# A hybrid decoder layer on eight cores: cached keys stored from SBUF, gates by Tanh, smaller bias-table scratch, one exponential per batch, and K/V stores issued by ScalarE

## What was changed

The bias table is kept in 16 shifted replicas, written by one transfer from SBUF, and a head's table is loaded in 8 strips of 16 partitions. Keys of the cached sequences are loaded as float32 by SyncE into two buffers, cast to bfloat16 by GpSimd, and stored from the float32 buffer to the new cache; the memory-to-memory copies leave out those key rows, come in smaller pieces, seven to a head, with the rest at the output stage. Sigmoid and the heads' SiLU are made from Tanh with half the argument, and a VectorE operation multiplies (1 + tanh) with the bank; the factor one half goes into constants. The scores of all 2048 rows of a batch get one exponential. ScalarE issues the stores of new K and V rows, and the fence that waits for them stands later. The output stage starts with three row blocks instead of two, and takes banks in pairs as they come free.

```diff
     kvs_d = dt_out("kvs", [4, 2048, 3072])
-    gs_d = nc.dram_tensor("gscr", [12, 128, GP], F32).ap()
-    gs0_d = nc.dram_tensor("gscr0", [12, GP], F32).ap()
+    gs_d = nc.dram_tensor("gscr", [12, 16, GP], F32).ap()
...
     place[0] = o_Hc
-    kb = [tile(f"kb{i}", 1536, BF16) for i in range(3)]
-    vb = [tile(f"vb{i}", 1536, BF16) for i in range(5)]
-    kts = [tile(f"kts{i}", 1536, BF16).rearrange("p (h k) -> p h k", h=12) for i in range(2)]
-    pts = [tile(f"pts{i}", 240, BF16) for i in range(2)]
+    kf32 = [tile(f"kf32_{i}", 1536) for i in range(2)]
+    kb = [tile(f"kb{i}", 1536, BF16) for i in range(2)]
+    vb = [tile(f"vb{i}", 1536, BF16) for i in range(3)]
+    kts = [tile("kts0", 1536, BF16).rearrange("p (h k) -> p h k", h=12)]
+    pts = [tile(f"pts{i}", 384, BF16) for i in range(2)]
     rds = tile("rds", 48)
     oss = tile("oss", 48)
+    kts.append(tile("kts1", 1536, BF16, at=o_w4).rearrange("p (h k) -> p h k", h=12))
...
-        s = add("gs", v_g=st.t.v_g, done0=d_gs.next(), done=d_gs.next())
+        s = add("gs", v_g=st.t.v_g, done=d_gs.next())
...
-    bg = [(b, r0, nr) for b in range(4) for (r0, nr) in [(128 * q, 128) for q in range(15)] + [(1920, 112), (2032, 12)]]
+    bg = []
+    for b in range(4):
+        vs = [(b, "v", r0, nr) for (r0, nr) in [(128 * q, 128) for q in range(15)] + [(1920, 112), (2032, 12)]]
+        ks = [(b, "k", r0, 16) for r0 in range(0, 1536, 256)]
+        for n_, x in enumerate(vs):
+            bg.append(x)
+            if n_ % 3 == 1:
+                bg.append(ks.pop(0))
...
-            s = add("T", hd=hd, i=i, load=d_Tt[i].next(), gs=st.gs, Tfree=B.Tt)
+            s = add("T", hd=hd, i=i, load=[d_Tt[i].next() for _ in range(8)][-1], gs=st.gs, Tfree=B.Tt)
...
-                s.need = bank(b, s.out)
-                D.sg = s.out
+                s.sg = D.sg = v_ev.next()
+                s.need = bank(b, s.sg)
...
+    def s_kload(b, ct):
         def f():
-            s = add("cload", what=what, b=b, ct=ct, hT_free=hT_read[0])
-            s.i, s.need = (kr if what == 0 else vr).next()
-            s.load = (d_kb if what == 0 else d_vb)[s.i].next()
-            TL[(what, b, ct)] = s
+            s = add("kload", b=b, ct=ct, hT_free=hT_read[0])
+            s.i, s.need = fr.next()
+            s.load = d_kf[s.i].next()
+            s.j, s.kb_free = kr.next()
+            s.k = p_kb.next()
+            s.store = [d_ko[s.i].next() for _ in range(2 if ct == 0 else 1)][-1]
+            fr.freed[s.i] = (s.k, s.store)
+            TL[(0, b, ct)] = s
         return f
...
+    def s_vload(b, ct):
         def f():
-            kl, vl = TL[(0, b, ct)], TL[(1, b, ct)]
-            s = add("ctile", b=b, ct=ct, i=kl.i, load=kl.load, vi=vl.i, v=vl.load, hT_free=hT_read[0], g=[])
+            s = add("vload", b=b, ct=ct, hT_free=hT_read[0])
+            s.i, s.need = vr.next()
+            s.load = d_vb[s.i].next()
+            TL[(1, b, ct)] = s
+        return f
+
...
+            s = add("ctile", kl=kl, j=kl.j, k=kl.k, hT_free=hT_read[0], w4=w4_free, g=[])
...
-            kr.freed[s.i] = (g.pe,)
-            TL[(b, ct)] = s
+            kr.freed[s.j] = (g.pe,)
+            TL[(2, b, ct)] = s
...
-    def s_score(q, b, li, ct):
+    def s_score(b, ct):
         def f():
...
+            c = TL[(2, b, ct)] if ct < 7 else None
+            s = add("cscore", b=b, ct=ct, c=c, need=sc.free + bank_free[4], new=[a_ev.now(), v_ev.now(), v_ksm.now()])
+            bank_free[4] = ()
...
-    def s_exp(q):
+    def s_exp(b):
...
+            s = add("cexp", b=b, ss=sc.ss, hT_free=hT_read[0])
...
+            s.bias = [v_sps.next() for _ in range(2)][-1]
+            s.pts = [a_pts.next() for _ in range(2)][-1]
+            sc.free = (s.pts,)
+            TL[(3, b)] = s
...
+    def s_pv(b, ct):
...
+            e_ = TL[(3, b)]
+            v = TL[(1, b, ct)] if ct < 7 else None
+            s = add("cpv", b=b, ct=ct, pi=e_.pi, pts=e_.pts, v=v, need=bank_free[5] if ct == 0 else ())
...
-    order_ = [(q, li, b, ct) for q, (b, cts, new) in enumerate(chunks) for li, ct in enumerate(cts)]
...
     seq = []
...
+    for b in range(5):
+        for ct in range(7):
+            if b < 4:
+                seq.append(("k", b, ct))
+            if b > 0:
+                seq.append(("p", b - 1, ct))
+            if b < 4 and (b, ct) != (0, 0):
+                seq.append(("s", *((b, ct - 1) if ct else (b - 1, 6))) if ct else None)
+        if b < 4:
+            seq.append(("s", b, 6))
+            seq.append(("s", b, 7))
+        if b > 0:
+            seq.append(("p", b - 1, 7))
+        if b < 4:
+            seq.append(("e", b, None))
+    seq = [x for x in seq if x is not None]
...
             tables()
+        if it == 6:
+            table_rows()
...
-    table_rows()
...
-        weave(ps, prev, 5)
+        weave(ps, prev, 7)
...
+    wring = Ring(4)
+    w4_free = wfree[4]
...
-    fA = fence(a_ev, a_vb, a_kst, v_ev, v_vb, v_kst, v_ksm, pe_kvt, pe_vb, pe_s, pe_nd, v_mix, v_s, a_P, *d_kv, *d_ks)
+    fA = fence(a_ev, a_vb, v_ev, v_vb, pe_kvt, pe_vb, pe_s, pe_nd, v_mix, v_s, a_P)
     conv1 = c_proj(0) + [c_Dg(0)] + c_proj(1)
-    weave(conv1, prev + fins, 2)
-    fB = fence(a_acc, v_acc, v_rec, v_mix, pe_nd, pe_s, v_s, a_P)
+    weave(conv1, prev + fins)
+    fB = fence(a_kst, v_kst, v_ksm, *d_kv, *d_ks, a_acc, v_acc, v_rec, v_mix, pe_nd, pe_s, v_s, a_P)
...
+        side2.insert(20 + 22 * q, wo_job(0, q))
...
-    weave(conv2[:n1], side2[:last_load + 1], len(bg))
+    weave(conv2[:n1], side2[:last_load + 1])
...
+    pairs = [0, 1, 2, 3]
...
         s = add("omm", tt=tt, half=half, rows=128 if tt < 8 else 16, mixr=(v_mix.now(),) if tt < 8 else (v_mix.now(), v_fin.now()), fence=fT)
-        s.b = [4 * (tt % 2) + 2 * half + n for n in range(2)]
+        q = pairs.pop(0)
+        s.b = [2 * q, 2 * q + 1]
+        OT[tt].b[half] = q
...
-        if 0 < tt and tt + 1 < 9:
-            o_load(tt + 1)
+        if tt + 2 < 9:
+            o_load(tt + 2)
...
+    OT[2] = Step("o", b={})
     o_mm(0, 0)
     o_mm(1, 0)
+    o_mm(2, 0)
+    o2 = OT[2]
+    copy_some(len(bg))
     o_mm(0, 1)
     o_fin(0)
+    OT[2].b, OT[2].s4 = o2.b, o2.s4
     o_mm(1, 1)
     o_fin(1)
-    for tt in range(2, 9):
+    o_mm(2, 1)
+    o_fin(2)
+    for tt in range(3, 9):
         o_mm(tt, 0)
         o_mm(tt, 1)
         o_fin(tt)
...
-                b, r0, nr = s.at
-                h.dma_start(out=kvs_d[b, r0:r0 + nr, :], in_=ckv_d[b, 4 + r0:4 + r0 + nr, :]).then_inc(s.done[0], 16)
+                b, part, r0, nr = s.at
+                if part == "v":
+                    h.dma_start(out=kvs_d[b, r0:r0 + nr, 1536:3072], in_=ckv_d[b, 4 + r0:4 + r0 + nr, 1536:3072]).then_inc(s.done[0], 16)
+                else:
+                    rows = [[16 * 3072, 16], [3072, 12], [1, 1536]]
+                    h.dma_start(out=bass.AP(kvs_d.tensor, (b * 2048 + r0) * 3072, rows),
+                                in_=bass.AP(ckv_d.tensor, (b * 2048 + r0 + 4) * 3072, rows)).then_inc(s.done[0], 16)
             elif s.kind == "gs":
                 e.wait_ge(s.v_g)
-                h.dma_start(out=gs0_d, in_=gfull[0:12].rearrange("p a b -> p (a b)")).then_inc(s.done0[0], 16)
-                e.wait_ge(s.done0)
-                h.dma_start(out=bass.AP(gs_d.tensor, 0, [[GP, 128], [128 * GP, 12], [1, GP]]),
-                            in_=bass.AP(gs0_d.tensor, 0, [[0, 128], [GP, 12], [1, GP]])).then_inc(s.done[0], 16)
+                h.dma_start(out=gs_d, in_=gfull[0:12].rearrange("p a b -> p (a b)").unsqueeze(1).broadcast_to([12, 16, GP])).then_inc(s.done[0], 16)
...
-                h.dma_start(out=Tt[s.i], in_=bass.AP(gs_d.tensor, s.hd * 128 * GP + 127, [[GP - 1, 128], [383, 3], [1, 256]])).then_inc(s.load[0], 16)
-            elif s.kind == "kvout":
-                e.wait_ge(s.out)
-                h.dma_start(out=kvo_d[s.idx, :, 512 * s.half:512 * s.half + 512], in_=kst[s.ki].rearrange("p t d -> p (t d)")).then_inc(s.store[0], 16)
-                if s.half == 1:
-                    e.wait_ge(s.ksm)
-                    h.dma_start(out=bass.AP(kvs_d.tensor, 2044 * 3072 + 128 * s.idx, [[2048 * 3072, 4], [3072, 4], [1, 128]]),
-                                in_=ksm[s.mi][0:16, :]).then_inc(s.store2[0], 16)
+                for a in range(8):
+                    h.dma_start(out=Tt[s.i][16 * a:16 * a + 16], in_=bass.AP(gs_d.tensor, s.hd * 16 * GP + 127 - 16 * a, [[GP - 1, 16], [383, 3], [1, 256]])).then_inc(s.load[0], 16)
...
+            elif s.kind == "kload":
+                rows = [[16 * 3072, 32], [3072, 4]] if s.ct < 3 else [[3072, 128]]
+                r0 = s.b * 2048 + (512 * s.ct if s.ct < 3 else 1536 + 128 * (s.ct - 3))
+                e.wait_ge(s.hT_free)
+                e.wait_all(s.need)
+                h.dma_start(out=kf32[s.i], in_=bass.AP(ckv_d.tensor, r0 * 3072, rows + [[1, 1536]])).then_inc(s.load[0], 16)
+            elif s.kind == "ctile":
+                s = s.kl
```

(168 more changed lines are left out.)

58 lines of the change are left out of this document (16 added, 42 removed).

## The computation

```python
h = rms_norm(x, norm_pre)
z = h @ w_in                                   # [q | k | v | gate_attn | conv_a | conv_b | gate_conv]
att = attend(q, k, v)                          # patterns (128,1), (512,4), (2048,16), bias by distance
u = c_a * sigmoid(c_b)
c = depthwise_causal_conv(concat(conv_prefix, u), conv_dw_w, conv_dw_b)
c = silu(layer_norm(c)) @ conv_pw_w + conv_pw_b
mix = concat(att * silu(g_att), c * silu(g_conv))
y = x + rms_norm(mix @ w_out, norm_post)
# for the sequences with a cache: rows rows - kk*dilation of [cache ; new], and
new_kv_sample = concat(cache_kv, new_kv)[:, 4:]
```

## Baseline

| what | value |
|---|---|
| time, median of 3 runs (lowest to highest) | 1435.32 us (1432.7 to 1436.66) |
| the profiled execution, its time | 1428.7 us |
| its span on the slowest core | 1427.1 us |
| TensorE busy, whole span | 1182.4 us (83%) |
| VectorE, ScalarE, GpSimd busy | 603.8, 401.5, 117.4 us |
| heads, 270 to 870 us: TensorE busy, granted clock, DMA share | 551.0 us, 0.95, 0.98 |
| 870 to 960 us | 59.9 us, 0.79, 0.79 |
| 960 to 1040 us | 67.5 us, 0.87, 0.48 |
| 1040 to 1130 us | 56.4 us, 0.78, 1.03 |
| 1130 to 1230 us | 71.0 us, 0.79, 0.61 |
| 1230 to 1300 us | 53.1 us, 0.87, 0.94 |
| output, 1300 to 1427 us | 113.4 us, 0.94, 0.34 |
| chain: replication of the bias table in memory, from 82.90 us | 74.60 us |
| copies of the cache on SyncE's queue | 60 of 1536 KB, 4 of 1344, 4 of 144 |
| key loads | 28 of 384 KB in bfloat16, the first at 888.4 us, the last at 1262.2 us |

### Profiler output for the unedited kernel

The page is one execution under the profiler, slowest core; times in us unless marked ns, Lnnn a source line. Parts: engine busy times, 40 slices in busy tenths (PEclk is TensorE's granted clock), DMA queues, the critical chain, the costliest instruction groups (busy, mean ns, idle before and its releaser), DMA issues.

```text
span 1427.1 us, 21824 instructions; the slowest of 8 cores (1396.9 to 1427.1 us)
## 1 busy us (share of the span) xinstructions
PE 1182.4 (83%) x8358; PEld 661.4 (46%) x8358; DVE 603.8 (42%) x1060; ACT 401.5 (28%) x736; POOL 117.4 (8%) x161
## 2 busy tenths in 40 slices
PE   2978699999999998989899998667866886587996
PEld 2744345454555555454555555334433444353442
DVE  4641125353536463554635463446221255231434
ACT  5541122232332324142423324231111035111111
POOL 3530000000000000000000000100100111110000
PEclk9979787889999999999999999779978887698999
DMA  8979999999999999999999886972699953994442
GB/s 262 251 148 145 165 183 163 175 178 180 180 171 183 169 186 173 168 194 152 193 167 187 155 146 150 186 126 60 106 180 149 166 85 54 124 144 124 154 171 96
DMA packets 54096, 226.45 MB, mean 159 GB/s; under 512 B 14526, under 2 KB 20670, under 8 KB 47451
## 3 DMA queue, kind: packets, MB, share of 16 engines
q1 hardware_dynamic: 22830, 160.22, 51.1%
q0 software_dynamic: 30672, 62.44, 32.4%
q10 hardware_dynamic: 493, 2.40, 0.6%
HBM read 265.94 MB, written 129.19 MB: 277 GB/s over the span
## 4 chain that ended last, share of the span: by engine, by line
PE 63%; DMA 13%; ACT 7%; another core or an unknown queue 6%; DVE 6%; issue 4%; POOL 0%; DVEq 0%; ACTq 0%; SPq 0%; POOLq 0%
PE bank L1191 39%; PE bank L1356 8%; DMA kb<-ckv 4%; DMA woutb<-wout 3%; PE bank L1243 3%; PE bank L1293 2%; PE bank L1306 2%; PE bank L1274 2%; PE bank L1307 2%; DMA wbf<-win 2%; DVE bank L1617 1%; ACT L1455 1%; DMA xt<-xc 1%; PE bank L1282 1%
## 5 line engine op out<-in xcount | busy, mean ns | idle before, releaser
L1191 PE MATMUL bank<-hTo,wbf 128*128 128x512 bf16 (+2 forms) x3008 | 494.1, 317 | 24.2 <-ACT sig L1388 11.6
L1191 PEld LDWEIGHTS bank<-hTo,wbf 128*128 128x128 bf16 x3008 | 228.3, 100 | 268.9 <-issue 93.1
L1191 PE MATMUL bank<-hTc,wbf 128*128 128x512 bf16 x768 | 181.6, 394 | 7.8 <-DVE ks_all L1587 5.1
L1191 PEld LDWEIGHTS bank<-hTc,wbf 128*128 128x128 bf16 x768 | 75.5, 101 | 101.0 <-issue 33.2
L1306 PE MATMUL bank<-Pt,Vb 128*128 128x64 bf16 (+2 forms) x456 | 76.8, 244 | 49.5 <-ACT Pt L1453 36.6
L1617 DVE SCALAR_TENSOR_TENSOR bank<-bank,Tt 128x256 f32<-128x256 f32 (+1 forms) x252 | 76.8, 361 | 84.9 <-PE bank L1293 68.0
L1316 PE MATMUL bank<-identb,kb 128*128 128x128 bf16 x336 | 33.5, 243 | 72.3 <-DMA kb<-ckv 41.8
L1705 POOL DMA_DIRECT2D wbf<-win x60 | 32.2, 540 | 737.0 <-PE bank L1191 737.0
L1644 DVE COPY kts<-bank 128x512 bf16<-128x512 bf16 x84 | 33.5, 421 | 136.3 <-PE bank L1316 136.0
L1591 DVE COPY vf<-bank 128x512 f32<-128x512 f32 (+1 forms) x36 | 18.6, 519 | 155.5 <-ACT vT L1432 155.5
L1632 DVE RECIPROCAL ad<-ad 128x256 f32<-128x256 f32 x48 | 83.6, 1742 | 0.0
(11 more groups left out here) (146 smaller groups left out, 1333.3 us busy)
## 6 DMA issues: line engine op xcount, KB each, us to landing
kvs<-ckv SPq DMA_DIRECT2D x60, 1536.0 KB, 41.0
wbf<-win POOLq DMA_DIRECT2D x60, 512.0 KB, 23.7
kvo<-kst SPq DMA_DIRECT2D x48, 256.0 KB, 14.7
kb<-ckv POOLq DMA_DIRECT2D x28, 384.0 KB, 13.5
vb<-ckv POOLq DMA_DIRECT2D x28, 384.0 KB, 20.5
xt<-xo SPq DMA_DIRECT2D x8, 1024.0 KB, 8.4
xt<-xc SPq DMA_DIRECT2D x8, 1024.0 KB, 6.2
xr<-xo SPq DMA_DIRECT2D x8, 1024.0 KB, 6.8
```

What stands on the lines that cost most here:

```text
L1191: ins = h.matmul(bk(s.b)[:, 0:s.n], wbf[s.w.j][:, k, :], (hTc if s.src == "c" else hTo)[:, k, s.t0:s.t0 + s.n], start=(k == 0), stop=(k == ...
```

## On the chip

Slower: a run takes 3.2% more time than it did.

The changed kernel took 1480.59 us (median; 1477.45 to 1482.3) beside 1435.99 us for the kernel before on the same chip: a ratio of 1.0316, 95% interval 1.0286 to 1.0346. It is slower by some 45 us. The profiled execution spans 1475.9 us on its slowest core, 48.8 us more than the 1427.1 us of before. In the profiled execution of the kernel before, cores 0 to 3 were granted a clock of 0.890 and cores 4 to 7 one of 0.904 (medians), and the slowest of cores 4 to 7 took 1416.5 us, near the 1417 us that this kernel took on the chips of the experiments, so that the change costs nearer 60 us than 45.

The account below looks back on a forecast made before the run. The prediction took TensorE as the engine the end waits for, idle at the start, between heads and convolution, and in the convolution stretch; -15 -10 -10 -30 -5 = -70 gave 1365 us, range 1310 to 1420.

Parts of the forecast that it names:

- The heads: Twelve heads: exponential's table loads leave the chain, -15 us, of which 5 given back; net -10 us.
- a lump of 5 us: Heads: 5 us given back for each gate's VectorE operation before its bank is free, and ScalarE's issue of K/V stores.
- The output stage: Output stage after the convolution stretch: counted as 5 us faster.
- The convolution stretch: Convolution with cached keys: large copies leave, weight loads are spread, float32 keys load and store; counted as 30 us faster.
- the prediction's sum of DMA time: Convolution stretch: 76 us more DMA in 340 us whose DMA was busy about 258; it just fits.
- the way to slower: Convolution stretch: two key buffers held until stores land, tiles 14 us each, about 100 us more, 1465 us; slower overall 0.12.
- The start: Start, bias tables: replication in memory removed, 74.6 us on the chain, VectorE's real wait 16.8 us; counted -15 us.
- the fence: Behind the heads: no longer waits for K/V stores, 13.42 us on the chain; counted -10 us.

## Afterwards

### Why the prediction was wrong

It forecast 1365 us, 70 us faster; the kernel became 45 us slower beside the 1436 us of the kernel before in that comparison, and about 63 us slower (1480 us) beside the 1417 us that the kernel before took where the experiments ran. The main cause, shown by undoing the parts: making the heads' gates of Tanh and a VectorE operation costs 49 us net (1480 us with it, 1431 us with Silu on ScalarE), and leaving 8 copies of the cache for the output stage costs 36 us (1444 us without them). Without both, the kernel takes 1398 us, 1.4% less than the 1418 us of the kernel before on that chip. Two steps of the forecast failed, the price of the gates in the heads and the copies that it moved at no price; a third, the stretch of the cached keys, had its sign wrong.

- **The heads, forecast 10 us faster, became 32 us slower (41 beside core 5 of the kernel before, which was granted a clock of 0.900 where core 3 had 0.890).** This is the first step that failed. The forecast took 15 us off for twelve table loads of 1.28 us on the chain and gave 5 back for the new VectorE operation and ScalarE's issue of the K/V stores. The table load did go, as forecast: of 57 loads of ScalarE 11 are left, and none in the heads. The Trainium skill says the same in "ScalarE: Activation LUTs", section "Table sets: the hidden batching unit": Tanh lies in the set of the exponential. But the prediction priced the new VectorE operation by a lump of 5 us instead of by its place in VectorE's order. It stands ahead of four merge additions that were ready earlier, waits 3.21 us for its projection and its Tanh, and makes all that follows late, once in a block of projection and attention of one head, which took 69.4 us instead of 65.0. With only the merge and the gate exchanged, the kernel took 1452 us and a block 66.4, so the place in the order is 28 of the 49 us; the other 21, of VectorE's added work and the banks held longer, less what the table loads save, were not taken apart. TensorE's clock is lower beside it: in the tail of a block the mean granted clock was 0.64 where it had been 1.00 (2.4 GHz), and the same 75 matmuls took 12.32 us instead of 7.78, of which 1.7 us are more idle time and 2.9 us longer matmuls.
- **The output stage, forecast 5 us faster, became 30 us slower.** This is the second step that failed. The prediction counted on the copies that leave the convolution stretch and gave the place where they go no price; the wait for output weights, which it hoped to shorten, was part of its 30 us for that stretch. Counted from the diff, 7 times 12 is 84 of 92. The 8 others share the DMA engines with the last output weights: 72.7 us from issue to use instead of 40.2, and 36.7 us with none left. In the Trainium skill, "DMA: Bandwidth & Descriptors", section "Queues, rings and completion order", each DMA engine takes turns between its queues, packet by packet. The runs agree in so far as copies on SyncE's queue slowed loads on GpSimd's (72.7 us beside them, 36.7 without); that the turns are by packet, no run here shows.
- **The convolution stretch, forecast 30 us faster, became 21 us slower** from the first key to the issue of the weights. The transfers did fit, as the prediction's sum of DMA time said: the DMA share from 987 to 1235 us was 0.81. What it named as the way to slower came in part: each of two float32 buffers is held until its store lands, and SyncE waited 197 us for stores. Tiles came 10.2 us apart, not 14. With the stores taken out and whole cache rows copied in memory again, they came 8.9 us apart and the stretch took 264 us instead of 299. The kernel before, where key loads and not stores stood on the chain, needed 278.
- **The start, forecast 15 us faster, became 11 us faster, and the fence, forecast 10, gave 23** up to the first cached key. These steps were right in kind. That the fence gave more is in part luck: six table loads of 1.28 us, which the prediction did not count there, left the same stretch of the chain.

Another explanation of the heads, that ScalarE's issue of the K/V stores slows them, fell: the stores stayed with ScalarE in the kernel with the gates by Silu again, whose blocks take 64.8 us.

### What to carry to other kernels

When work moves to another engine, find its place in that engine's order and ask what stands behind it and when that was ready; here an operation of 0.7 us that waited 3 us for its input, on an engine that is 42% busy, made a block of 65 us about 3 us longer by its place alone. A wait in the profile can name only the first victim of such an order: with that one bank freed by ScalarE, the wait moved to the next buffer (32.2 us in all instead of 24.6), and ten blocks took 693.7 us instead of 693.9. When transfers are thinned in one stage, count where the remainder is issued, and what is loaded beside it.

### What the runs showed that was not expected

With the table loads back, a head's block takes 64.8 us, as fast as any measured here, though 34 of the 57 loads (1.28 us each) stand in that kernel; with the loads gone, the gates on VectorE and the merge ahead, it takes 66.4 us. What the loads alone cost was not measured, since no kernel here is without them and without the VectorE operation. The two losses, in heads and output, were independent to within 3 us of 85, while the store of keys from SBUF gave back at the start most of what it cost in the convolution stretch, 28 of 35 us.
